# An encoder layer on Trainium2: output products of the position half moved into the attention units, and the attention half's first weights loaded early

## The chip, the cores and the metric

The kernel runs on one core of a Trainium2 chip (trn2). The metric is the device time of one execution in microseconds, as a median over several runs. Lower is better. The engines are called by these names: TensorE (PE, its weight loads PEld), VectorE (DVE), ScalarE (ACT), GpSimd (POOL) and SyncE (SP), which issues most of the DMAs.

## The reference

One encoder layer is applied to two batches of 512 tokens with 1024 columns. What matters here is the middle of the layer:

```python
h = x @ w_in                       # q | k | v | f
attn = windowed_gqa(q, k, v, rel_table, sink)     # 8 heads x 64 = 512 columns
four = fourier_mix(f, w_f)                        # 4 groups x 128 = 512 columns
mix = concatenate([rms_norm(attn, g_attn), rms_norm(four, g_four)]) @ w_o
x = layer_norm(ALPHA * x + mix, ln1_g, ln1_b)
x = layer_norm(ALPHA * x + conv_ffn(x, ...), ln2_g, ln2_b)
```

`rms_norm` divides each token's row by the root of its mean square and multiplies by a gain. The gain can be put into `w_o`, and the division is one factor per token, so the kernel multiplies first and scales each product of `w_o` on its way out of PSUM: by `rf[t]` (the "position half", from `four`) and by `ra[t]` (the "attention half", from `attn`).

## The kernel before, in words

The program is one instruction list per engine, written out by hand, with semaphores between the lists. Nothing is reordered: where an instruction waits, all that stands behind it on its engine waits too. A fp32 product is computed as three products of fp32r parts (`mm3`, lines 793 to 795): high by high, low by high, high by low. For each operand, ScalarE writes the high part (a copy to fp32r) and VectorE the low part (the difference).

**Attention.** There are 16 units, each one block of 128 queries of one batch and one group of four heads (`unit(n)`, from `PAIRS`). TensorE's loop over n issues the scores of unit n+2 (`scores`), the transposes of unit n's probabilities (`turn_probs`), and the product of unit n-1's probabilities with the values (`weigh_values`). VectorE adds the bias (`logits`) and makes low parts (`probs_low`), ScalarE does exponentials and high parts, GpSimd normalises (`normalise`). After every second unit a pair is complete: ScalarE copies the result to `mah` and squares it into `sqa` (`attn_high`), VectorE makes `mal` (`attn_low`), GpSimd adds the squares of the four heads in two steps into `sqA` (`attn_squares`, lines 722 and 724).

**The weights `w_o`.** They come in four parts p = 0 to 3: position half and attention half of the columns 0 to 511, then of 512 to 1023. SyncE loads them (`load_wo`), ScalarE and VectorE make the high and low parts with the gain (`wo_high`, `wo_low`, four each). For p = 0 they are placed after the units in `WO_UNITS`.

**The output products.** There are 16 groups g, each 128 tokens by 512 columns (`GROUPS`): first tokens t = 0 to 3 with the left columns, then the same with the right ones, then t = 4 to 7 with left and right. Each has a product of the position half (`out_four(g)`) and one of the attention half (`out_attn(g)`), of 4 x 3 matmuls of 512 columns. Before, `out_four(0)` stands at unit 14, `out_four(1)` at unit 15, and after the last unit come `weigh_values(15)`, `out_four(2)`, `out_attn(0)`, `attn_square_sums`, `out_attn(1)`, `out_attn(2)`; then g = 3 to 15 in turn. `attn_square_sums` is 16 matmuls with one column that sum `sqA` over channels; VectorE turns the sums to `va`, GpSimd `va` to `ra`.

**The way out.** VectorE's `out_add(g)` evicts the position product into `acc` (with a bias), adds the attention product (line 1582) and then raises `w_free`. A product may enter a PSUM bank again when `w_free` says that it is empty: `four_bank(g)` and `attn_bank(g)` give the banks, three each. Behind `out_add(0)` stands `wo_low(3)`, four instructions. When both column halves of a token block are done, the scaled input (`resid`, made by GpSimd, semaphore `x0_ready`) is added and the block is normalised.

TensorE then runs the two feed-forward products to the end of the kernel, the most of the span.

## Time and profile before

| | |
|---|---|
| median of 3 runs | 976.88 us (976.59 to 977.04) |
| the profiled execution | 977.38 us |
| its span | 975.6 us |
| TensorE busy | 953.8 us, 98% |
| VectorE busy | 789.5 us, 81% |
| ScalarE busy | 488.9 us, 50% |
| GpSimd busy | 276.3 us, 28% |
| mean granted clock of TensorE | 0.995 |

The span runs from the first to the last recorded instruction; the execution's time has 1.8 us more around it. All times inside the trace are microseconds from the span's start. Matmuls are pipelined: the next one starts before the last has ended, so starts are compared with starts, and 12 matmuls of one product start 0.23 us apart. A granted clock of 1.00 is 2.4 GHz, 0.50 is 1.2 GHz. An instruction is listed with the line that issues it, often that of a helper.

### The profile page before, as it was taken

What the parts mean: (1) busy time and instruction counts of PE and PEld (TensorE: products, weight loads), DVE (VectorE), ACT (ScalarE), POOL (GpSimd) and SP (SyncE); (2) the same over time, 40 slices, a digit from 0 to 9 for tenths busy, and PEclk for the clock granted to TensorE, in tenths of its full rate; (3) what the DMA queues carried; (4) which work ended last, traced back from release to release, by engine and by line L of the source; (5) the groups of instructions that cost most, each with busy time, mean ns of one, the idle gap of its engine ahead of it and who ended that gap; (6) DMA issues with size and microseconds to landing.
All of it is one profiled execution on the core that took longest, in us unless ns stands there. A gap on an engine that the chain in (4) does not pass through costs nothing.

```text
span 975.6 us, 12198 instructions
## 1 busy us (share of the span) xinstructions
PE 953.8 (98%) x4442; PEld 791.8 (81%) x4442; DVE 789.5 (81%) x1159; ACT 488.9 (50%) x740; POOL 276.3 (28%) x261
## 2 busy tenths in 40 slices
PE   7999999999999999999999999999999999999996
PEld 5888888788788788888888888888888878888885
DVE  6665587886586799888888888898978769997698
ACT  6574577897303664455445445544555565333200
POOL 2400327774860000001101100100000199790032
PEclk9999999999999999999999999999999999999999
DMA  8335145709131224554563654654526895564212
GB/s 312 97 66 173 39 115 185 247 1 269 76 130 44 86 66 110 130 149 115 123 173 91 146 144 105 155 136 120 140 77 239 343 350 189 193 234 174 110 66 108
DMA packets 110811, 142.08 MB, mean 146 GB/s; under 512 B 21163, under 2 KB 72319, under 8 KB 110752
## 3 DMA queue, kind: packets, MB, share of 16 engines
q1 hardware_dynamic: 104352, 129.69, 40.0%
q0 software_dynamic: 5184, 9.44, 7.1%
q10 hardware_dynamic: 1216, 2.17, 0.7%
q8 instruction: 36, 0.59, 0.3%
q14 instruction: 23, 0.19, 0.1%
HBM read 112.18 MB, written 47.97 MB: 164 GB/s over the span
## 4 chain that ended last, share of the span: by engine, by line
PE 82%; DVE 8%; DMA 3%; issue 3%; ACT 3%; SPq 1%; POOL 0%; DVEq 0%; ACTq 0%
PE ps L793 26%; PE ps L794 26%; PE ps L795 26%; DMA db_raw<-in_w_down 2%; DVE bn L1289 1%; DVE prob L1507 1%; DVE acc L1854 1%; ACT prob L2092 1%; DVE pTl L1286 1%; PE ps L1142 1%; PE ps L1013 1%; DMA acc<-in_x_prompt 1%; ACT pTh L1904 1%; PE ps L828 1%; DVE db_lo L1286 1%
## 5 line engine op out<-in xcount | busy, mean ns | idle before, releaser
L793 PE MATMUL ps<-db_hi,ga_hi 128*128 128x512 f32 x252 | 98.3, 390 | 1.0 <-DVE db_lo L1286 1.0
L795 PE MATMUL ps<-db_hi,ga_lo 128*128 128x512 f32 x252 | 98.1, 389 | 0.0
L794 PE MATMUL ps<-db_lo,ga_hi 128*128 128x512 f32 x252 | 98.1, 389 | 0.0
L793 PE MATMUL ps<-x1h,wa_hi 128*128 128x512 f32 x192 | 75.6, 394 | 0.0
L2213 ACT ACTIVATE hc<-U,taps 128x512 f32<-128x512 f32 x60 | 48.7, 813 | 53.6 <-DVE U L1689 41.4
L795 PE MATMUL ps<-x1h,w_lo 128*128 128x512 f32 x192 | 74.8, 389 | 0.0
L794 PE MATMUL ps<-x1l,wa_hi 128*128 128x512 f32 x192 | 74.7, 389 | 0.0
L1904 ACT ACTIVATE ga_hi<-ga_raw 128x1536 fp32r<-128x1536 f32 x21 | 31.3, 1490 | 66.8 <-DMA db_raw<-in_w_down 35.6
L2218 ACT ACTIVATE hc<-hc 128x512 f32<-128x512 f32 x44 | 27.9, 633 | 71.1 <-DVE hc L1706 71.1
L738 POOL TENSOR_TENSOR acc<-acc,gain_bc 128x1024 f32<-128x1024 f32 x12 | 37.9, 3158 | 83.5 <-ACT bias_bc L1904 83.5
L1286 DVE TENSOR_TENSOR ga_lo<-ga_raw,ga_hi 128x1536 fp32r<-128x1536 f32 x21 | 48.0, 2285 | 15.9 <-ACT ga_hi L1904 15.9
L793 PEld LDWEIGHTS ps<-db_hi,ga_hi 128*128 128x128 f32 x252 | 47.3, 188 | 11.6 <-ACT part_sum L1904 1.6
L794 PEld LDWEIGHTS ps<-db_lo,ga_hi 128*128 128x128 f32 x252 | 47.3, 188 | 9.8
L795 PEld LDWEIGHTS ps<-db_hi,ga_lo 128*128 128x128 f32 x252 | 47.3, 188 | 9.7
L1286 DVE TENSOR_TENSOR w_lo<-w_raw,wa_hi 128x512 fp32r<-128x512 f32 (+1 forms) x64 | 54.8, 883 | 0.0
L1904 ACT ACTIVATE wa_hi<-w_raw 128x1024 fp32r<-128x1024 f32 x44 | 46.4, 1062 | 16.3 <-DVE w_raw L1607 15.9
L765 POOL DMA_DIRECT2D ts_scratch<-ts_scratch x9 | 7.3, 811 | 154.7 <-DVE gated L1716 154.7
L761 POOL DMA_DIRECT2D ts_scratch<-in_w_down x9 | 7.6, 842 | 142.9 <-DVE gated L1718 142.9
L1904 ACT ACTIVATE U<-ps 128x512 f32<-128x512 f32 x60 | 35.6, 593 | 24.3 <-PE ps L795 24.2
L1702 DVE SCALAR_TENSOR_TENSOR hc<-U,taps,hc 128x511 f32<-128x511 f32 x60 | 43.1, 746 | 5.5 <-ACT hc L2213 5.5
L1706 DVE SCALAR_TENSOR_TENSOR hc<-U,taps,hc 128x511 f32<-128x511 f32 x60 | 43.3, 749 | 1.4
L2092 ACT ACTIVATE prob<-prob,negm 128x257 f32<-128x257 f32 (+1 forms) x64 | 35.9, 562 | 12.6 <-DVE negm L1507 12.5
(321 smaller groups left out, 2961.0 us busy)
## 6 DMA issues: line engine op xcount, KB each, us to landing
w_raw<-in_w_up SPq DMA_DIRECT2D x44, 512.0 KB, 4.8
ga_raw<-gs_scratch SPq DMA_DIRECT2D x21, 768.0 KB, 4.6
ts_scratch<-in_w_down SPq DMA_DIRECT2D x12, 768.0 KB, 14.8
gs_scratch<-gsum SPq DMA_DIRECT2D x9, 1024.0 KB, 4.5
db_raw<-ts_scratch SPq DMA_DIRECT2D x12, 768.0 KB, 5.9
db_raw<-in_w_down SPq DMA_DIRECT2D x9, 768.0 KB, 7.6
ts_scratch<-in_w_down POOLq DMA_DIRECT2D x18, 256.0 KB, 5.1
gs_scratch<-gated SPq DMA_DIRECT2D x9, 512.0 KB
```

Of the source, the lines that this page charges most:

```text
L738: chain.mark(pool.tensor_tensor(dst, dst, gain_bc[:], ALU.mult))
L793: pe.matmul(out, whi, xhi, start=start, stop=False, skip_group_check=onto)
L794: pe.matmul(out, whi, xlo, start=False, stop=False, skip_group_check=onto)
L795: return pe.matmul(out, wlo, xhi, start=False, stop=stop, skip_group_check=onto)
L828: last = pe.transpose(ps[:, x_bank(i), t * P:(t + 1) * P], acc[:, b * TB + t, k * P:(k + 1) * P], ident[:])
L1286: dve.tensor_tensor(out, full, f32(hi), ALU.subtract).then_inc(done, 1)
L1702: chain.mark(dve.scalar_tensor_tensor(out=hc[:, part, b, 1:SEQ], in0=src[:, 0:SEQ - 1], scalar=tap(v, part, 0), in1=hc[:, part, b, 1:SEQ], ...
L1706: dve.scalar_tensor_tensor(out=hc[:, part, b, 0:SEQ - 1], in0=src[:, 1:SEQ], scalar=tap(v, part, 1), in1=hc[:, part, b, 0:SEQ - 1], op0=AL ...
L1904: ins = act.activation(out, in_, ACT.Copy, scale=scale) if scale != 1.0 else act.activation(out, in_, ACT.Copy)
L2092: act.activation(prob[:, n % 3, j, 0:1 + width], prob[:, n % 3, j, 0:1 + width], ACT.Exp, bias=negm[:, n % 3, j:j + 1], scale=-1.0, accum_ ...
L2213: act.activation(hc[:, part, b, :], src, ACT.Identity, bias=taps[:, 1, col + 2 * FT:col + 2 * FT + 1], scale=taps[:, 0, col + 2 * FT:col + ...
L2218: act.activation(hc[:, 0, b, :], hc[:, 0, b, :], ACT.Gelu).then_inc(gelu_done, 1)
```

## The change

The third and fourth `wo_high`/`wo_low` of the first position half move to units 5 and 10. `wor0A`, the raw weights of the first attention half, gets another place in SBUF and is loaded when the logits of unit 13 are done, and its high and low parts are made two after unit 14 and two after unit 15. `out_four(0)` to `out_four(3)` stand at the end of units 12 to 15, behind the `weigh_values` there. Behind `weigh_values(15)` come `attn_square_sums` and `out_attn(0)` to `out_attn(3)`. The first two position products share bank 5; VectorE scales them into a new tile `ahead` (`early_four`, in units 13 and 14, semaphore `early_out`), and `out_add(0)` and `out_add(1)` add the attention product to it. The bias that they leave out is added by GpSimd to `resid` (512 columns, for t = 0 and 1). `wo_low(3)` moves from behind `out_add(0)` to behind `out_add(2)`. The banks of the position products change, and with them one wait before the first feed-forward products. Two semaphores, `f_hi` and `odd_out`, become one, `f_out`.

```diff
--- before.py
+++ after.py
@@ -69,7 +69,18 @@
 STAT_BLOCKS, NORM_BLOCKS = (2, 4, 5, 6), (3, 5, 6, 7)
 
 
-WO_UNITS = (3, 4, 10, 12)
+WO_UNITS = (3, 4, 5, 10)
+EARLY = 2
+
+
+def freq_count(n):
+
+    return n + 1 if n < 2 else 2 * n
+
+
+def odd_count(n):
+
+    return min(2 * n + 3, 16)
 
 
 def key_blocks(blk):
@@ -155,7 +166,7 @@
 
 
 def four_bank(g):
-    return (5, 2)[g] if g < 2 else (1, 2, 5)[(g + 1) % 3]
+    return 5 if g < EARLY else (5, 2, 1)[(g - EARLY) % 3]
 
 
 
@@ -278,11 +289,12 @@
     sqa = at("sqa", [P, GRP * P], F32, 69376)
     sqA = at("sqA", [P, NSEQ, SEQ], F32, 124672)
     resid = at("resid", [P, TB, D], F32, 87808)
+    ahead = at("ahead", [P, EARLY, 512], F32, 104192)
     woh0F = at("woh0F", [P, 4, 512], F32R, 52992)
     wor0F = at("wor0F", [P, 4, 512], F32, 61184)
     wol0F = at("wol0F", [P, 4, 512], F32R, 61184)
     woh0A = at("woh0A", [P, 4, 512], F32R, 204544)
-    wor0A = at("wor0A", [P, 4, 512], F32, 163584)
+    wor0A = at("wor0A", [P, 4, 512], F32, 0)
     wol0A = at("wol0A", [P, 4, 512], F32R, 163584)
     woh1F = at("woh1F", [P, 4, 512], F32R, 171776)
     wor1F = at("wor1F", [P, 4, 512], F32, 188160)
@@ -376,12 +388,12 @@
         set_hi, set_lo, ab_lo_done, sink_ready = [sem(n) for n in (
             "set_hi", "set_lo", "ab_lo_done", "sink_ready")]
 
-        bf_done, X_hi_done, X_lo_done, s1_ps, f_hi, f_lo, s2_ps, odd_out, four_out, mf_lo, sq_done, sqf_done, ss_ps, var_mix, rstd_mix = [sem(n) for n in (
-            "bf_done", "X_hi_done", "X_lo_done", "s1_ps", "f_hi", "f_lo", "s2_ps", "odd_out", "four_out", "mf_lo", "sq_done", "sqf_done", "ss_ps",
+        bf_done, X_hi_done, X_lo_done, s1_ps, f_out, f_lo, s2_ps, four_out, mf_lo, sq_done, sqf_done, ss_ps, var_mix, rstd_mix = [sem(n) for n in (
+            "bf_done", "X_hi_done", "X_lo_done", "s1_ps", "f_out", "f_lo", "s2_ps", "four_out", "mf_lo", "sq_done", "sqf_done", "ss_ps",
             "var_mix", "rstd_mix")]
 
-        s_ps, logit_done, sink_set, ex_done, p_ready, pt_ps, pt_hi, pt_lo, pv_done, o_sq, o_lo, sqa_done = [
-            sem(n) for n in ("s_ps", "logit_done", "sink_set", "ex_done", "p_ready", "pt_ps", "pt_hi", "pt_lo", "pv_done", "o_sq",
+        early_out, s_ps, logit_done, sink_set, ex_done, p_ready, pt_ps, pt_hi, pt_lo, pv_done, o_sq, o_lo, sqa_done = [
+            sem(n) for n in ("early_out", "s_ps", "logit_done", "sink_set", "ex_done", "p_ready", "pt_ps", "pt_hi", "pt_lo", "pv_done", "o_sq",
                              "o_lo", "sqa_done")]
 
         wo_hi, wo_lo, wf_ps, wa_ps, w_free, gb_ready, xn_ready, x0_ready, x1T_ps, y1_done, x1_lo = [sem(n) for n in (
@@ -509,8 +521,9 @@
             load_wo(0)
             for j in range(4 * (QUADS // CHUNK)):
                 start_weight_sum(j)
+            sp.wait_ge(logit_done, GRP * (UNITS - 2))
+            load_wo(1)
             sp.wait_ge(logit_done, GRP * UNITS)
-            load_wo(1)
             load_wo(2)
             sp.dma_start(gain_bc[:], ln_in_g.partition_broadcast(P)).then_inc(gb_in, 16)
             sp.dma_start(bias_bc[:], ln_in_b.partition_broadcast(P)).then_inc(gb_in, 16)
@@ -744,7 +757,12 @@
             pool.wait_ge(wo_lo, 16)
             for t in range(TB):
                 pool.wait_ge(xn_ready, t + 1)
-                pool.tensor_tensor(resid[:, t, :], resid[:, t, :], gain_bc[:], ALU.mult).then_inc(x0_ready, 1)
+                if t < EARLY:
+                    chain.mark(pool.tensor_tensor(resid[:, t, :], resid[:, t, :], gain_bc[:], ALU.mult))
+                    chain.settle()
+                    pool.tensor_tensor(resid[:, t, 0:512], resid[:, t, 0:512], bias_bc[:, 0:512], ALU.add).then_inc(x0_ready, 1)
+                else:
+                    pool.tensor_tensor(resid[:, t, :], resid[:, t, :], gain_bc[:], ALU.mult).then_inc(x0_ready, 1)
             for t in range(TB, TT):
                 pool.wait_ge(xn_ready, t + 1)
                 residual(acc[:, t, :])
@@ -1038,12 +1056,12 @@
                 b, tok = t // TB, slice(t % TB * P, (t % TB + 1) * P)
                 if g == 0:
                     pe.wait_ge(pt_lo, pt_before(12))
-                elif g == 1:
-                    pe.wait_ge(logit_done, 63)
-                elif g == 2:
-                    pe.wait_ge(logit_done, 64)
-                else:
-                    pe.wait_ge(w_free, max(g - 2, 2))
+                elif g <= EARLY:
+                    pe.wait_ge(early_out, g)
+                elif g <= EARLY + 2:
+                    pe.wait_ge(logit_done, g + 60)
+                else:
+                    pe.wait_ge(w_free, g - 2)
                 for k in range(4):
                     pe.wait_ge(wo_lo, 8 * h + k + 1)
                     last = mm3(ps[:, four_bank(g), :], mfh[b][:, k, tok], mfl[b][:, k, tok], woh[2 * h][:, k, :], wol[2 * h][:, k, :],
@@ -1057,8 +1075,10 @@
                     pe.wait_ge(pt_lo, pt_before(UNITS))
                     pe.wait_ge(logit_done, 64)
                     pe.wait_ge(o_lo, PAIRS.index((t % TB, b)) + 1)
-                elif g == 3:
-                    pe.wait_ge(o_lo, 8)
+                else:
+                    pe.wait_ge(w_free, g - 2)
+                    if g == 3:
+                        pe.wait_ge(o_lo, 8)
                 for k in range(4):
                     pe.wait_ge(wo_lo, 8 * h + 4 + k + 1)
                     last = mm3(ps[:, attn_bank(g), :], mah[b][:, k, tok], mal[b][:, k, tok], woh[2 * h + 1][:, k, :], wol[2 * h + 1][:, k, :],
@@ -1114,8 +1134,6 @@
             for n in range(UNITS):
                 if n == 1:
                     project(11, 1)
-                if n >= UNITS - 2:
-                    out_four(n - UNITS + 2)
                 for j in range(GRP):
                     if n + 2 < UNITS:
                         scores(n + 2, j)
@@ -1123,10 +1141,11 @@
                         turn_probs(n, j - 1)
                 if n:
                     weigh_values(n - 1)
+                if n >= UNITS - 4:
+                    out_four(n - UNITS + 4)
             weigh_values(UNITS - 1)
-            out_four(2)
+            attn_square_sums()
             out_attn(0)
-            attn_square_sums()
             out_attn(1)
             out_attn(2)
 
@@ -1143,7 +1162,8 @@
                 last.then_inc(x1T_ps, 1)
 
             for g in range(3, 16):
-                out_four(g)
+                if g > EARLY + 1:
+                    out_four(g)
                 for k in X1_BLOCKS.get(g, ()):
                     turn_x1(0, k)
                 out_attn(g)
@@ -1204,6 +1224,7 @@
             pe.wait_ge(w_free, 14)
             for k in range(KT):
                 plain(0, 0, k, k == 0, k == KT - 1)
+            pe.wait_ge(w_free, 15)
             for k in range(KT):
                 turn_x1(1, SEQ1[k])
                 plain(0, 1, k, k == 0, k == KT - 1)
@@ -1440,7 +1461,7 @@
             wi_low(15)
 
             def freq_low(n):
-                dve.wait_ge(f_hi, n + 1)
+                dve.wait_ge(f_out, freq_count(n))
                 lo_part(Fl[:], ps[:, n % 2, :], Fh[:], f_lo)
 
             def four_mix(n):
@@ -1448,7 +1469,7 @@
 
 
                 y, even, odd = mixed[n % 2], ps[:, 6 + n % 2, 0:256], odd_rows[n % 2][:]
-                dve.wait_ge(odd_out, n + 1)
+                dve.wait_ge(f_out, odd_count(n))
                 if n >= 2:
                     dve.wait_ge(sq_done, n - 1)
                 dve.tensor_tensor(by_freq(y[:, 0:256]), by_class(even), by_class(odd), ALU.add).then_inc(four_out, 1)
@@ -1518,6 +1539,14 @@
                 cols = slice(blk * P, (blk + 1) * P)
                 lo_part(mal[b][:, :, cols], ps[:, 6 + e % 2, :].rearrange("p (j q) -> p j q", j=GRP), mah[b][:, :, cols], o_lo)
 
+            def early_four(g):
+
+                t, h = GROUPS[g]
+                dve.wait_ge(wf_ps, g + 1)
+                if g == 0:
+                    dve.wait_ge(rstd_mix, 1)
+                dve.tensor_scalar(ahead[:, g, :], ps[:, four_bank(g), :], rf[:, t:t + 1], None, ALU.mult).then_inc(early_out, 1)
+
             def wo_low(p, k):
                 dve.wait_ge(wo_hi, 4 * p + k + 1)
                 gain = V_GMIX + (4 if p % 2 == 0 else 0) + k
@@ -1544,6 +1573,8 @@
                 for j in range(GRP):
                     if n + 2 < UNITS:
                         logits(n + 2, j)
+                    if n >= UNITS - 3 and n < UNITS - 3 + EARLY and j == 0:
+                        early_four(n - UNITS + 3)
                     if n == 1 and j == 1:
                         proj_low(11)
                     if j == 1 and n >= 4 and n % 2 == 0:
@@ -1554,8 +1585,9 @@
                         probs_low(n, j - 1)
                 if n == UNITS - 1:
                     attn_low(UNITS // 2 - 2)
-                    for k in range(4):
-                        wo_low(1, k)
+                if n >= UNITS - 2:
+                    for k in range(2):
+                        wo_low(1, 2 * (n - UNITS + 2) + k)
             attn_low(UNITS // 2 - 1)
             for k in range(4):
                 wo_low(2, k)
@@ -1567,10 +1599,13 @@
                 cols = slice(512 * h, 512 * h + 512)
                 dve.wait_ge(wf_ps, g + 1)
                 if g == 0:
-                    dve.wait_ge(rstd_mix, 1)
+                    dve.wait_ge(early_out, EARLY)
                     dve.wait_ge(rstd_mix, 2)
+                elif g == EARLY:
                     dve.wait_ge(gb_ready, 1)
-                if t < TB:
+                if g < EARLY:
+                    pass
+                elif t < TB:
                     chain.mark(dve.scalar_tensor_tensor(out=acc[:, t, cols], in0=ps[:, four_bank(g), :], scalar=rf[:, t:t + 1],
                                                         in1=bias_bc[:, cols], op0=ALU.mult, op1=ALU.add))
                 else:
@@ -1580,7 +1615,7 @@
                 dve.wait_ge(wa_ps, g + 1)
                 chain.settle()
                 dve.scalar_tensor_tensor(out=acc[:, t, cols], in0=ps[:, attn_bank(g), :], scalar=ra[:, t:t + 1],
-                                         in1=acc[:, t, cols], op0=ALU.mult, op1=ALU.add).then_inc(w_free, 1)
+                                         in1=ahead[:, g, :] if g < EARLY else acc[:, t, cols], op0=ALU.mult, op1=ALU.add).then_inc(w_free, 1)
                 if done_group(t) == g + 1:
                     dve.wait_ge(w_free, g + 1)
                     if t < TB:
@@ -1662,7 +1697,7 @@
 
             for g in range(16):
                 out_add(g)
-                if g == 0:
+                if g == 2:
                     for k in range(4):
                         wo_low(3, k)
                 for t in range(TT):
@@ -2033,13 +2068,13 @@
                 act.wait_ge(s1_ps, n + 1)
                 if n:
                     act.wait_ge(s2_ps, n)
-                copy(Fh[:], ps[:, n % 2, :], f_hi)
+                copy(Fh[:], ps[:, n % 2, :], f_out)
 
             def odd_high(n):
                 act.wait_ge(s2_ps, n + 1)
                 if n >= 2:
                     act.wait_ge(four_out, 3 * (n - 1))
-                copy(odd_rows[n % 2][:, 1:256], ps[:, 2 + n % 2, 1:256], odd_out)
+                copy(odd_rows[n % 2][:, 1:256], ps[:, 2 + n % 2, 1:256], f_out)
 
             def four_high(n):
                 b, g = divmod(n, FG)
@@ -2133,9 +2168,9 @@
                     attn_high(n // 2 - 1)
                 if n in WO_UNITS:
                     wo_high(0, WO_UNITS.index(n))
-                elif n == UNITS - 1:
-                    for k in range(4):
-                        wo_high(1, k)
+                elif n >= UNITS - 2:
+                    for k in range(2):
+                        wo_high(1, 2 * (n - UNITS + 2) + k)
             attn_high(UNITS // 2 - 1)
 
             def residual_norm(t):
```

## Rows read from the trace of the kernel before

**Rows 1.** The page's busy time of each engine, share of the span, and instructions
```profile
PE 953.8 (98%) x4442; PEld 791.8 (81%) x4442; DVE 789.5 (81%) x1159; ACT 488.9 (50%) x740; POOL 276.3 (28%) x261
```

**Rows 2.** Waits of TensorE: who waited for whom, total us, times, longest
```profile
PE ps L999 <- DVE negm L1507: 2.5, 6, 0.7
PE ps L793 <- DVE acc L1582: 2.3, 1, 2.3
PE ps L793 <- DVE db_lo L1286: 1.0, 1, 1.0
```

**Rows 3.** Timeline of TensorE: start us, us, instruction, idle before it
```profile
230.43 0.39 PE L795 MATMUL ps<-pTh,vzl 128*128 128x512 f32 x1
230.65 0.39 PE L793 MATMUL ps<-woh0F,mfh 128*128 128x512 f32 x1
...
233.37 0.39 PE L793 MATMUL ps<-woh0A,mah 128*128 128x512 f32 x1
...
236.10 1.84 PE L1074 MATMUL ps<-ones,sqA 128*128 128x1 f32 x16
...
243.15 0.39 PE L795 MATMUL ps<-woh0A,mal 128*128 128x512 f32 x1
245.89 0.80 PE L793 MATMUL ps<-woh0F,mfh 128*128 128x512 f32 x1 [2.35 <-DVE acc L1582]
...
253.01 0.39 PE L793 MATMUL ps<-woh1F,mfh 128*128 128x512 f32 x1
```

**Rows 4.** Windows of TensorE: stretch, us, busy, instructions, granted clock, DMA share, GB/s
```profile
205.00:209.00 4.00, 3.76 (x25) 1.00 0.00 0
209.00:213.00 4.00, 4.00 (x26) 1.00 0.01 4
245.90:249.10 3.20, 3.20 (x8) 0.50 0.79 314
249.10:253.00 3.90, 3.90 (x18) 0.99 0.01 4
```

**Rows 5.** Timeline of VectorE, in two stretches
```profile
185.34 0.69 DVE L1286 TENSOR_TENSOR pTl<-ps,pTh 128x512 fp32r<-128x512 f32 x1 [0.39 <-ACT pTh L1904]
...
240.92 0.75 DVE L1582 SCALAR_TENSOR_TENSOR acc<-ps,ra,acc 128x512 f32<-128x512 f32 x1
241.59 2.73 DVE L1524 SCALAR_TENSOR_TENSOR wol1A<-wor1A,vec,woh1A 128x512 fp32r<-128x512 f32 x4
...
245.08 0.75 DVE L1582 SCALAR_TENSOR_TENSOR acc<-ps,ra,acc 128x512 f32<-128x512 f32 x1
```

**Rows 6.** Timeline of ScalarE, in two stretches
```profile
178.32 0.71 ACT L2113 ACTIVATE woh0F<-wor0F,vec 128x512 fp32r<-128x512 f32 x1
...
232.03 0.61 ACT L1904 ACTIVATE mah<-ps 128x512 fp32r<-128x512 f32 x1
232.50 0.62 ACT L2107 ACTIVATE sqa<-ps 128x512 f32<-128x512 f32 x1
```

**Rows 7.** Timeline of GpSimd, in two stretches
```profile
182.89 0.46 POOL L724 TENSOR_TENSOR sqA<-sqa 128x128 f32<-128x128 f32 x1
...
233.20 0.74 POOL L722 TENSOR_TENSOR sqa<-sqa 128x256 f32<-128x256 f32 x1 [1.77 <-ACT sqa L2107]
234.02 0.87 POOL L724 TENSOR_TENSOR sqA<-sqa 128x128 f32<-128x128 f32 x1
238.22 1.65 POOL L735 TENSOR_TENSOR ra<-va,half_neg 128x8 f32<-128x8 f32 x1 [3.33 <-DVE va L1563]
244.55 9.44 POOL L747 TENSOR_TENSOR resid<-resid,gain_bc 128x1024 f32<-128x1024 f32 x4 [4.68 <-DVE wol1A L1524]
```

**Rows 8.** DMA issues from 205 to 345 us: KB each, median us to landing
```profile
wor0A<-in_w_o SPq DMA_DIRECT2D x2, 512.0 KB, 5.8
...
wor1A<-in_w_o SPq DMA_DIRECT2D x2, 512.0 KB, 13.1
```

## The prediction, before the change was run

> **What bounds the kernel now.** I read the page's busy times first: TensorE is busy for 98% of the span, so a change of 0.1% or more must alter what TensorE waits for or the clock that it runs at [rows 1]. The list of TensorE's waits comes second: apart from the first DMA it sits idle for a few short stretches only, and the longest of them, 2.3 us at L793, ends with an instruction of VectorE at L1582 [rows 2]. No wait behind it is over 1.0 us, so what is won or lost there should reach the end of the kernel at its full size. The timeline of TensorE shows where this wait lies: the last matmul of `out_attn(2)` starts at 243.15, and `out_four(3)` starts at 245.89 [rows 3]. The windows show its second price: the granted clock is 0.50 (1.2 GHz) for the 3.2 us behind the gap, with 8 matmuls in it, and 0.99 after it, with 18 in 3.9 us [rows 4].
>
> Why TensorE waits there: `out_four(3)` waits for `w_free` 2, which VectorE gives at the end of `out_add(1)`. Between `out_add(0)` and `out_add(1)` VectorE does the four low parts of `wo_low(3)`, 2.73 us in a row [rows 5].
>
> **What the removed wait is worth.** A product of 12 matmuls takes 233.37 - 230.65 = 2.72 us at full clock. Without a wait and a slow clock, `out_attn(3)` would be over 2 x 2.72 after 243.15 + 0.23 = 243.38, at 248.82; the product after it starts at 253.01 instead [rows 3]. So 253.01 - 248.82 = 4.2 us are to be had: 2.5 us of waiting and 1.7 us of clock. In the new order `out_four(3)` stands in unit 15. Four attention products then follow each other; the fourth needs only `w_free` 1. I count -4.2.
>
> **The new wait.** In the new order `attn_square_sums` stands directly behind `weigh_values(15)`. It needs `sqa_done` 8, `o_sq` 8 and `o_lo` 8, and they come from the result of that very product. The way is: ScalarE copies the product to `mah` and squares it into `sqa`, and GpSimd adds the squares in two steps. In the trace of before this chain starts at 232.03 and ends at 234.02 + 0.87 = 234.89, so it takes 2.86 us [rows 6, 7]. There it costs nothing, since TensorE is busy with `out_four(2)` and `out_attn(0)` until the sums start at 236.10 [rows 3]. After the change that cover is gone: `out_four(3)` is already done, `out_attn(0)` stands behind the sums. TensorE could issue 0.23 us after the start of its last matmul, and that matmul ends after 0.39 (230.43, the last of `weigh_values(15)`) [rows 3]: 0.16 us more. With 0.05 for each of two hand-overs the wait costs 0.16 + 0.10 + 2.86 = 3.1 us. The end from below is a second GpSimd addition of 0.46 us, as at 182.89, instead of 0.87: 2.7 us [rows 7]. The end from above is 3.3 us. I take 3.1, since the same ScalarE and VectorE work (`wo_high(2)`, `wo_low(2)`) follows the chain as before. The Trainium skill ("SBUF — State Buffer", on what makes the engines contend) says that a VectorE instruction with two SBUF inputs and a GpSimd instruction that reads SBUF exclude each other; that is how `wo_low` could stretch this addition. By that rule alone, with no `wo_low` beside this addition, the sum below would be +0.6, and with one it stays at +1.0.
>
> **The clock behind the new wait.** An idle stretch of 2.35 us was followed by 3.2 us at 1.2 GHz [rows 2, 4]. The new one is longer, so I expect the same drop and the same loss, 1.7 us. From below it is 0 (the clock does not fall), from above 3.4 us (it stays low twice as long).
>
> **Moved weight halves.** `WO_UNITS` puts the third `wo_high`/`wo_low` of the position half from unit 10 to 5, and the fourth from 12 to 10. Unit 10 keeps one such pair. In units up to 11 TensorE waits for the ScalarE and VectorE zigzag, so the added pair at unit 5 counts there: a `wo_high` keeps ScalarE busy for 0.71 us (178.32) [rows 6]. VectorE's `pTl` at 185.34, in the unit in question, already waits 0.39 us for ScalarE [rows 5], so nearly the whole of it goes through; I take 0.6. From about 209 on TensorE itself sets the pace: it is busy for 3.76 of 4 us in the window before and for all of the next [rows 4]. Short gaps that a window doesn't resolve may take up a little there, and I choose 0.2 of the 0.24 that the earlier window lacks. I count +0.4, with 0 and +0.7 as ends. What is won at unit 12, where the pair leaves ScalarE and VectorE, is worth nothing, because TensorE is the bound there.
>
> **Moved products.** `out_four(0)` to `out_four(3)` need the same 48 matmuls wherever they stand: 0 on TensorE. `out_four(0)` pushes the scores of unit 15 back by 2.7 us. The chain from them to `turn_probs(15)` (logits, exponentials, normalisation) stays covered, because behind them TensorE has `out_four(1)` and `out_four(2)` to do that stood later before, 2 x 2.72 us. `early_four` adds two evictions to VectorE, of about 0.75 us each (as L1582) [rows 5]; the second waits for `wf_ps` 2, with `attn_low(5)` and the low parts of unit 14 queued behind it. These are needed for `weigh_values(14)`, some 6 us of TensorE work later, so I count 0; without that cover it would be 0.75. `out_add(0)` and `out_add(1)` lose their first instruction in return.
>
> **Later steps.** With the sum below, `out_attn(3)` ends at 253.0 + 1.0 = 254.0 and `out_attn(4)` starts a product later, at 256.7. `wo_low(3)` now stands behind `out_add(2)`, which ends 0.8 us after `out_attn(2)`, at 254.0 - 2.7 + 0.8 = 252.1; its first part is there at 252.8, its last at 254.8. GpSimd waits for the last and so starts on `resid` at 254.8 instead of 244.55, four tiles in 9.44 us, so 2.4 a tile, and now half an addition more (1.2) for the first two [rows 7]: the first is ready at 258.4. VectorE asks for it behind `out_attn(4)` and its eviction, at 256.7 + 2.7 + 0.8 = 260.2. So 0, with 1.8 us of cover for VectorE, and about two groups more before TensorE would feel it. The DMAs: `wor0A` goes out when the logits of unit 13 are done, about 212, and with 5.8 us to landing [rows 8] it is there long before unit 14 ends. The other loads have 1 MB less ahead of them; `wor1A` took 13.1 us from its issue [rows 8], which now lies near 226, and VectorE needs it at 252. The new order of the semaphores `f_out` asks for no more than before, and the wait for `w_free` 15 before the second `plain` column has `out_attn(15)` and the first column in front of it. All 0. `w_free` 1 needs GpSimd's `ra`, which ends 238.22 + 1.65 - 236.10 = 3.8 us after the sums' start [rows 3, 7], and `out_attn(0)`, which ends 1.8 + 2.7 + 1.7 (slow clock) = 6.2 after it; with the eviction 7.0 us, where `out_attn(3)` comes 11.6 after it.
>
> **The sum.** -4.2 + 3.1 + 1.7 + 0.4 = +1.0 us. The profiled execution took 977.38 us (span 975.6 and 1.8 around it), 0.5 above the median of the three runs; the difference is taken over to the median: 976.88 + 1.0 = 977.9 us.
>
> **The rivals.**
>
> *The clock does not fall.* The new gap could be spread so that full clock is kept. Then the 1.7 of the new order are saved: -0.7 us, 976.2. For it speaks that TensorE is dense on both sides of the gap; against it, that a shorter gap in the same state was followed by 0.50. Chance 0.12.
>
> *The clock stays low for twice as long (slower).* Behind the old gap stood dense matmuls of 512 columns. Behind the new one stand the 16 matmuls of the square sums with one column each, 1.84 us at full clock [rows 3]. If these do not bring the clock back, it stays at 1.2 GHz through the first attention products, and the loss is 3.4 instead of 1.7: +2.7 us, 979.6. It decides from the point at which a second stretch of 3.2 us at 0.50 follows. Against it speaks that the sums keep weight loads going. Chance 0.24. The Trainium skill ("TensorE: Matmul & The Clock Gate", "What's actually happening") says that the slow state is the default and that activity releases it; whether one-column matmuls are activity enough, no row here shows.
>
> *The wait isn't there.* If the inputs of the sums were ready in time, the change would do what its order suggests: -4.2 + 0.4 = -3.8 us, 973.1. That needs the chain of 2.86 us to be hidden, and nothing stands between `weigh_values(15)` and the sums. Together with a gain that I don't see (denser units 12 to 15, at most 2 x 0.2) I give everything below -2 us 0.12.
>
> *Late weights or late tiles.* `wo_low(3)` or GpSimd's tiles come too late: only from 4 us (weights) or some 13 us (tiles) on. Chance 0.04, worth +2 or more.
>
> **How the numbers follow.** Two times of this kernel differ measurably from 0.2% on, 1.95 us. The forecast (one slow stretch, 977.9, itself 977.1 to 978.4 by the ends of its first and last terms: -4.2 + 2.7 + 1.7 + 0 and -4.2 + 3.3 + 1.7 + 0.7) has 0.48. Within 0.2% lie the forecast and the first rival, 0.60; slower are the long slow clock and the late weights, 0.28; faster 0.12. The lower end of the range is the case without a drop and with the small ends, -4.2 + 2.7 + 0 = -1.5, the upper one the long slow clock: 975.3 to 979.8 leaves about 0.2 outside.
>
> **What the profile would show.** TensorE's wait at L793 for VectorE's L1582 is gone; in its place one of about 2.8 us stands before the first matmul of the square sums (`ones`, `sqA`), released by GpSimd's addition. The clock is near 0.5 for 3 us from there, and the 16 matmuls take about 3.4 us. `out_four(0)` starts at about 216 and follows the values of units 11 to 14. The end of `out_attn(3)` lies at about 254 instead of 253. I'm wrong if the chain behind `weigh_values(15)` is shorter than 2.4 us, if the clock holds, or if a wait appears between units 5 and 11 that is longer than the moved pair.

## The result, and the profile after

The changed kernel takes 987.87 us (median of 4 runs, 986.73 to 988.96), the kernel before in the same comparison 976.74 us (4 runs, 975.69 to 977.04). The ratio is 1.0113, with a 95% interval of 1.0100 to 1.0125. The prediction was 977.9 with a range up to 979.8 and 0.28 for slower: it was wrong by 10 us. The profiled execution took 988.96 us with a span of 987.1, against 975.6 before; 11.5 us have to be found.

The page's busy times of the changed kernel come first, to be held against [rows 1]:

```profile
PE 957.5 (97%) x4442; PEld 794.1 (80%) x4442; DVE 793.6 (80%) x1159; ACT 488.2 (49%) x740; POOL 280.4 (28%) x263
```

TensorE is busy 3.7 us longer for the same 4442 matmuls, so part of the loss is a slower clock; the other 7.8 us are waits. The list of TensorE's waits in the changed kernel (who waited for whom, total us, times, longest) says which, below the first DMA, which is in both kernels:

```profile
PE ps L1161 <- DVE acc L1324: 4.9, 1, 4.9
PE ps L1017 <- DVE negm L1528: 3.1, 6, 1.1
PE ps L1094 <- POOL sqA L737: 2.9, 1, 2.9
```

The wait at L793 for L1582 in [rows 2] is gone. The wait before the square sums (L1094) is there with 2.9 us, as forecast. A third one of 4.9 us stands at L1161, which is in `turn_x1`: no step of the prediction has it. The timeline of TensorE (start, us, instruction, idle before it) gives the places, to be read against [rows 3]:

```profile
236.62 0.39 PE L813 MATMUL ps<-pTh,vzl 128*128 128x512 f32 x1
239.90 2.72 PE L1094 MATMUL ps<-ones,sqA 128*128 128x1 f32 x16 [2.88 <-POOL sqA L737]
242.48 0.77 PE L811 MATMUL ps<-woh0A,mah 128*128 128x512 f32 x1
...
247.72 0.40 PE L811 MATMUL ps<-woh0A,mah 128*128 128x512 f32 x1
...
255.90 0.39 PE L811 MATMUL ps<-woh1F,mfh 128*128 128x512 f32 x1
...
291.04 0.39 PE L813 MATMUL ps<-woh0F,mfl 128*128 128x512 f32 x1
296.36 1.09 PE L1161 MATMUL ps<-ident,acc 128*128 128x128 f32 x4 [4.94 <-DVE acc L1324]
...
302.34 0.39 PE L811 MATMUL ps<-woh1F,mfh 128*128 128x512 f32 x1
...
305.11 0.60 PE L1161 MATMUL ps<-ident,acc 128*128 128x128 f32 x4
```

The last matmul of `weigh_values(15)` starts at 236.62 and could be followed at 236.85. The square sums start at 239.90, `out_attn(0)` at 242.48, `out_attn(1)` at 247.72, and `out_four(4)` at 255.90 instead of 253.01. So up to there the change costs 2.9 us. The second gap lies between 291.27 and 296.36, just before the first transposes of group 10. The windows of TensorE (stretch, us, busy, instructions, granted clock, DMA share, GB/s) show a slow clock behind each gap, as [rows 4] did behind the old one:

```profile
236.60:239.90 3.30, 0.41 (x3) 1.00 0.56 161
240.90:247.70 6.80, 6.80 (x21) 0.50 1.03 413
...
291.40:296.30 4.90, 0.02 (x1) 0.92 0.27 107
296.40:301.20 4.80, 4.80 (x14) 0.50 0.29 114
```

Behind the first gap the clock is 0.50 for 6.8 us, twice as long as in [rows 4]. The sums take 2.72 instead of 1.84 us and `out_attn(0)` 247.72 - 242.48 = 5.24 instead of 2.86 (the product behind the sums in the kernel before, from 237.80 to 240.66): 0.9 + 2.4 = 3.3 us lost, where the prediction had 1.7. Behind the second gap it is 0.50 until 302.34; the four transposes and the 12 matmuls behind them take 302.34 - 296.36 = 5.98 us, and 291.57 - 288.37 = 3.20 in the kernel before, so 2.8 us.

What the sums waited for is the chain behind `weigh_values(15)`, here on ScalarE and then on GpSimd:

```profile
237.05 0.60 ACT L1939 ACTIVATE mah<-ps 128x512 fp32r<-128x512 f32 x1 [2.63 <-PE ps L813]
237.54 0.59 ACT L2142 ACTIVATE sqa<-ps 128x512 f32<-128x512 f32 x1
```

```profile
238.21 0.73 POOL L735 TENSOR_TENSOR sqa<-sqa 128x256 f32<-128x256 f32 x1 [3.29 <-ACT sqa L2142]
239.02 0.82 POOL L737 TENSOR_TENSOR sqA<-sqa 128x128 f32<-128x128 f32 x1
...
242.90 1.65 POOL L748 TENSOR_TENSOR ra<-va,half_neg 128x8 f32<-128x8 f32 x1 [3.06 <-DVE va L1595]
257.01 2.40 POOL L761 TENSOR_TENSOR resid<-resid,gain_bc 128x1024 f32<-128x1024 f32 x1 [12.46 <-DVE wol1A L1553]
259.49 1.29 POOL L763 TENSOR_TENSOR resid<-resid,bias_bc 128x512 f32<-128x512 f32 x1
...
263.22 2.15 POOL L763 TENSOR_TENSOR resid<-resid,bias_bc 128x512 f32<-128x512 f32 x1
...
294.81 0.55 POOL L662 TENSOR_TENSOR rstd<-ve,half_neg 128x1 f32<-128x1 f32 x1
```

From 237.05 to 239.84 this chain takes 2.8 us (2.86 in [rows 6, 7]); GpSimd's second addition is 0.82 us. Then GpSimd stands still for 12.46 us, until `wo_low(3)` is done, and starts on `resid` at 257.01 instead of 244.55 [rows 7]. The two bias halves take 1.29 + 2.15 = 3.4 us. From there to 294.81 it never pauses: its queue holds the rest of `resid`, and then, for each of t = 4 to 7, a product and an addition (`residual`) with one `rstd` of the first blocks behind them. The `rstd` at 294.81 is the fourth. The same queue before the change had a pause in this stretch, and the fourth `rstd` ran 12.8 us earlier:

```profile
262.49 0.56 POOL L649 TENSOR_TENSOR rstd<-ve,half_neg 128x1 f32<-128x1 f32 x1 [3.67 <-DVE ve L1299]
...
282.04 1.01 POOL L649 TENSOR_TENSOR rstd<-ve,half_neg 128x1 f32<-128x1 f32 x1
```

VectorE's instructions in the changed kernel, `wo_low(3)` and the normalisation that waits for the fourth `rstd`:

```profile
254.05 2.73 DVE L1553 SCALAR_TENSOR_TENSOR wol1A<-wor1A,vec,woh1A 128x512 fp32r<-128x512 f32 x4
...
295.40 0.81 DVE L1324 TENSOR_SCALAR acc<-acc,mv,rstd 128x1024 f32<-128x1024 f32 x1 [1.23 <-POOL rstd L662]
```

TensorE's transposes at 296.36 wait for this normalisation (L1324), which ends at 296.21. Before the change the same two steps, VectorE's L1303 and TensorE's L1142, had room between them:

```profile
284.08 0.80 DVE L1303 TENSOR_SCALAR acc<-acc,mv,rstd 128x1024 f32<-128x1024 f32 x1
```

```profile
288.37 0.60 PE L1142 MATMUL ps<-ident,acc 128*128 128x128 f32 x4
...
294.29 0.60 PE L1142 MATMUL ps<-ident,acc 128*128 128x128 f32 x4
```

VectorE was done at 284.88 and TensorE came at 288.37: 3.5 us of cover. Now VectorE is 296.21 - 284.88 = 11.3 us later and TensorE only 2.9, so 11.3 - 3.5 - 2.9 = 4.9 us of waiting, which is the row of L1161. The loss in this execution up to the next transposes is then 2.9 + 4.9 + 2.8 = 10.6 us; their starts, 305.11 and 294.29, are 10.8 us apart, of the 11.5 us. Nearly all of the rest is one short wait much later, which the kernel before does not have, at 799 us:

```profile
PE ps L811 <- ACT part_sum L1939: 0.6, 1, 0.6
```

It comes and goes between the executions whatever the kernel (0.5 us in that of e8, below, none in those of e5, e9 and e10), so it isn't tied to the change.

### The profile page after: what moved, and what is told of

Its sections match the earlier page's. It is cut to its first block, busy times and chain, and to the rows that moved or that the text cites. A ratio compares the mean times of both kernels' runs of the same rounds, so it can differ in the third digit from the quotient of the medians.

```text
span 987.1 us, 12213 instructions
## 1 busy us (share of the span) xinstructions
PE 957.5 (97%) x4442; PEld 794.1 (80%) x4442; DVE 793.6 (80%) x1159; ACT 488.2 (49%) x740; POOL 280.4 (28%) x263
## 4 chain that ended last, share of the span: by engine, by line
PE 81%; DVE 6%; POOL 4%; ACT 3%; issue 3%; DMA 2%; SPq 0%; DVEq 0%; POOLq 0%; ACTq 0%
PE ps L811 26%; PE ps L813 26%; PE ps L812 26%; DMA db_raw<-in_w_down 2%; DVE bn L1310 1%; ACT prob L2127 1%; POOL acc L753 1%; POOL acc L751 1%; DVE acc L1889 1%; DVE prob L1528 1%; DVE pTl L1307 1%; PE ps L1161 1%; ACT pTh L1939 1%; DMA acc<-in_x_prompt 1%; PE ps L846 1%
```

## The experiments

The edits are given against the changed kernel unless a sentence says otherwise. Each ratio is to the kernel before, run on the same chip; its medians there were 976.73 to 976.86 us.

**e1_low_parts_first: `wo_low(3)` back behind `out_add(0)`.**

```diff
-                if g == 2:
+                if g == 0:
                     for k in range(4):
                         wo_low(3, k)
```

> The changed kernel with the four low parts wo_low(3) back behind out_add(0) instead of out_add(2); nothing else. Theory A (two new waits of TensorE, each with a slow clock behind it): GpSimd can start on resid at about 251.5 us instead of 257.0, so its chain of additions and rstd ends some 5.5 us earlier, the wait of 4.9 us before the first transposes of x1 is gone and with it the 2.8 us of slow clock behind it: 7.7 us less than the changed kernel, about 980 us. The wait of 2.9 us before the square sums stays. Rival B (not the start of GpSimd but its two added bias halves, or its contention with VectorE, make it late): the wait stays for the greater part, at most 3 us less.

Measured: 979.28 us, ratio 1.0024 (1.0013 to 1.0035). The move of these four instructions costs 987.87 - 979.28 = 8.6 us of the 11.1. The wait at L1161 is gone, that of the sums stays at 2.9. GpSimd's timeline in this run:

```profile
250.54 2.42 POOL L761 TENSOR_TENSOR resid<-resid,gain_bc 128x1024 f32<-128x1024 f32 x1 [6.38 <-DVE wol1A L1553]
...
288.50 0.55 POOL L662 TENSOR_TENSOR rstd<-ve,half_neg 128x1 f32<-128x1 f32 x1
```

It starts 6.5 us sooner and reaches the fourth `rstd` 6.3 us sooner than in the changed kernel, which is more than the 4.9 us that TensorE waited there. The profiled executions differ by more than the medians, 988.96 - 979.33 = 9.6 us: this wait, the 2.8 of the clock behind it, and about half of the 3.3 behind the sums, since in this execution one slow stretch follows them, not two. Little cover is left: VectorE's normalisation ends at 289.90, and TensorE comes at 290.05.

**e2_sums_behind_product: the sums one product later.**

```diff
             weigh_values(UNITS - 1)
-            attn_square_sums()
             out_attn(0)
+            attn_square_sums()
             out_attn(1)
```

> The changed kernel with the square sums behind out_attn(0) instead of before it; nothing else. Theory A: the product covers 2.7 of the 3.0 us, so the wait and the slow clock of two stretches (3.4 us) go, TensorE is 6.2 us ahead at out_four(4); GpSimd starts 6.8 us earlier, but TensorE then asks 6.2 us earlier too, so the wait before the transposes of x1 stays at 4 to 5 us with its slow clock: about 6.5 us less, 981 us. Rival C (the clock isn't lost by this wait): only about 3 us less.

Measured: 981.68 us, ratio 1.0049 (1.0032 to 1.0065), so 6.2 us are won back, near 2.7 + 3.3 = 6.0. TensorE's waits from 205 us on in this run:

```profile
PE ps L1161 <- DVE acc L1324: 4.9, 1, 4.9
...
PE ps L1094 <- POOL sqA L737: 0.2, 1, 0.2
```

One product of 2.72 us covers the chain but for 0.2 us, and the late wait is untouched. So the two waits have two causes. In this run no slow stretch follows the sums.

**e3_both: the edits of e1 and e2 together.**

> Both edits at once. Theory A: no wait at the sums; GpSimd starts at about 247.5 us, the normalised tile 3 is there at about 286.7 where TensorE asks at about 285.2, a wait of 1 to 2 us: 975.5 us, or up to 978 if the clock still falls there. Rival B: 979 to 982 us.

Measured: 976.22 us, ratio 0.9992 (0.9983 to 1.0002). The two edits explain the whole loss: without both there is no difference from the kernel before that can be measured. A large wait is nowhere. But the 4.2 us that the new order was to bring aren't there either, and the windows of TensorE show a part of why:

```profile
239.50:242.30 2.80, 2.63 (x20) 1.00 0.97 372
243.30:246.70 3.40, 3.40 (x9) 0.50 1.03 420
```

The clock falls to 0.50 some 1 us behind the sums, though TensorE was idle for only 0.17 us in the stretch before (2.80 - 2.63). That takes back 1.7 us.

**e4_filled_wait: 26 transposes of the identity (results not used) in the place of the wait.**

```diff
             weigh_values(UNITS - 1)
+            keep_clock(26)
             attn_square_sums()
```

> The changed kernel with 26 transposes of the identity (into a free bank, their result unused) between weigh_values(15) and the square sums: TensorE works through the wait, the wait for GpSimd stays. Theory A with the clock as a price of its own: the sums take 1.7 instead of 2.6 us and out_attn(0) 2.7 instead of 5.2 us, 3.4 us less in all, 984.5 us; the wait before the transposes of x1 stays. Rival C (the slow stretch isn't the wait's doing): no difference to the changed kernel.

Measured: 987.09 us, ratio 1.0097 (1.0077 to 1.0116). The expectation was missed. The wait is filled, and still the windows show the drop:

```profile
236.60:240.30 3.70, 3.68 (x30) 1.00 0.45 132
...
242.90:246.50 3.60, 3.60 (x10) 0.55 1.02 419
```

It is one slow stretch of 3.6 us instead of 6.8, but the median is within the spread of the changed kernel's. One of the four executions took 983.67 us, near what was expected; the trace is that of another one, of 987.44, so what was different there isn't known. The idle time before the sums is not what alone brings the clock down: in the traced execution it fell without it.

**e5_units_alone: in the kernel before, only `WO_UNITS = (3, 4, 5, 10)`.**

> The kernel before with WO_UNITS (3, 4, 5, 10) and nothing else: one wo_high/wo_low pair more among the units that VectorE and ScalarE pace. Theory A, from the trace of the changed kernel (weigh_values(5) 0.4 us later than before, weigh_values(6) 1.0 us later): +0.6 us, 977.4 us. Rival: it is absorbed at units 12 and 13, no measurable difference.

Measured: 977.55 us, ratio 1.0008 (0.9999 to 1.0017): 0.8 us, which can't be told from none. Its trace has the effect at the place where it was expected; TensorE's timeline in unit 5:

```profile
187.51 0.45 PE L999 MATMUL ps<-kh,q 128*128 128x384 f32 x1 [1.07 <-DVE negm L1507]
```

In the kernel before, the same matmul started at 186.62 with 0.48 us idle ahead of it: 0.6 more wait, as the prediction took.

**e6_no_bias_halves: the changed kernel without GpSimd's two bias additions.** The left half of t = 0 and 1 lacks its bias in this kernel.

```diff
-                    chain.mark(pool.tensor_tensor(resid[:, t, :], resid[:, t, :], gain_bc[:], ALU.mult))
-                    chain.settle()
-                    pool.tensor_tensor(resid[:, t, 0:512], resid[:, t, 0:512], bias_bc[:, 0:512], ALU.add).then_inc(x0_ready, 1)
+                    pool.tensor_tensor(resid[:, t, :], resid[:, t, :], gain_bc[:], ALU.mult).then_inc(x0_ready, 1)
```

> The changed kernel without the two additions of the bias to resid on GpSimd (t = 0 and 1, left half; the bias is left out of the result there). Theory A (what counts is all GpSimd work ahead of the fourth rstd, and its start): the two took 1.29 + 2.15 = 3.4 us, so the wait of 4.9 us before the transposes of x1 shrinks to 1.5: 3.4 us less, 984.5 us, and up to 2.8 us less again if the clock then stays up. Rival D (only the late start counts, the additions hide in GpSimd's pauses): no difference.

Measured: 983.43 us, ratio 1.0073 (1.0059 to 1.0087), 4.4 us less than the changed kernel. TensorE's late wait is 2.3 us:

```profile
PE ps L1159 <- DVE acc L1322: 2.3, 1, 2.3
```

In this execution no slow clock follows it (1.00), which is worth 2.8 us more. But behind the same wait of 2.9 us before the sums the clock is low for longer than in the changed kernel (6.8 us):

```profile
239.50:249.80 10.30, 9.35 (x30) 0.50 0.96 385
```

From the start of the sums to `out_four(4)` this execution takes 257.65 - 240.45 = 17.2 us, the changed kernel 255.90 - 239.90 = 16.0. So 2.6 + 2.8 - 1.2 = 4.2 of the 4.4 us are found. GpSimd's queue is what the late wait hangs on: `wo_low(3)` stands where it stood, and less work on GpSimd shortens it.

**e7_earlier_gpsimd: e3, and GpSimd waits for 12 low parts instead of 16** (for `wo_low(2)`, not `wo_low(3)`).

```diff
-            pool.wait_ge(wo_lo, 16)
+            pool.wait_ge(wo_lo, 12)
```

> Both orders corrected (low parts wo_low(3) behind out_add(0), square sums behind out_attn(0)), and GpSimd waits for 12 low parts instead of 16 before it starts on resid. Theory A: GpSimd starts at about 246 instead of 248.2 us; TensorE already waits for nothing there, so the time stays at 976.2, less at most 0.5. If the wait were still a hidden part of it, 1 to 2 us less.

Measured: 975.61 us, ratio 0.9993 (0.9984 to 1.0002), no different from e3 by their intervals. GpSimd starts on `resid` at 244.59 instead of e3's 248.22. TensorE's waits from 205 us on have one new row:

```profile
PE ps L811 <- DVE acc L1617: 0.6, 1, 0.6
```

It is `out_attn(4)`, which waits for `out_add(1)`, in the way in which L793 did before the change, for 0.6 us instead of 2.3. `out_add(1)` stands behind `wo_low(3)`, and these four instructions of VectorE now take three times as long:

```profile
243.95 8.12 DVE L1553 SCALAR_TENSOR_TENSOR wol1A<-wor1A,vec,woh1A 128x512 fp32r<-128x512 f32 x4
```

In e3 they take 2.73 us, and GpSimd starts behind them; here GpSimd works on `resid` at the same time (and the same four take 8.13 us in e9, 7.39 in e10). So an earlier GpSimd is not simply worth nothing: it gives cover to the `rstd` and takes time from VectorE's low parts.

**e8_low_parts_one_later: the kernel before with `wo_low(3)` one group later, and nothing else.**

```diff
-                if g == 0:
+                if g == 1:
                     for k in range(4):
                         wo_low(3, k)
```

> The kernel before with wo_low(3) behind out_add(1) instead of out_add(0), and nothing else. If the gap of 2.5 us before out_four(3) with its slow clock of 1.7 us comes from these four instructions, w_free 2 is there at about 243.3 us, just as TensorE asks for it: 4.2 us less, 972.6 us. GpSimd then starts 1.5 us later, within the 3.6 us that tile 3 is early and the 3.7 us that GpSimd waits in between. Rival: GpSimd's lateness or another wait takes it back, 975 to 977 us.

Measured: 973.66 us, ratio 0.9972 (0.9962 to 0.9982). This is the lowest median of the study (e9, below, is within its interval), faster than both kernels, with one number changed. VectorE's timeline has the two instructions in their new order, `out_add(1)` ahead of the low parts:

```profile
242.69 0.75 DVE L1582 SCALAR_TENSOR_TENSOR acc<-ps,ra,acc 128x512 f32<-128x512 f32 x1
243.36 2.73 DVE L1524 SCALAR_TENSOR_TENSOR wol1A<-wor1A,vec,woh1A 128x512 fp32r<-128x512 f32 x4
```

In [rows 5] the low parts stood ahead of the second L1582. TensorE's timeline, against 245.89 and 253.01 of [rows 3]:

```profile
243.64 0.40 PE L793 MATMUL ps<-woh0F,mfh 128*128 128x512 f32 x1
...
249.10 0.39 PE L793 MATMUL ps<-woh1F,mfh 128*128 128x512 f32 x1
```

`out_four(3)` starts 2.25 us sooner and `out_four(4)` 3.9, since the clock stays up too. And GpSimd, which pays for it with a later start, 246.32 instead of 244.55:

```profile
246.32 9.47 POOL L747 TENSOR_TENSOR resid<-resid,gain_bc 128x1024 f32<-128x1024 f32 x4 [6.20 <-DVE wol1A L1524]
...
281.56 0.55 POOL L649 TENSOR_TENSOR rstd<-ve,half_neg 128x1 f32<-128x1 f32 x1
```

Its fourth `rstd` comes at 281.56, against 282.04 before. The pause of 3.67 us in its queue took up the delay. The whole kernel wins 2.7 to 3.1 us of the 3.9; in the profiled execution the difference is the late wait for `part_sum`, which costs 0.7 us there.

**e9_units_later: e7 with `WO_UNITS = (3, 4, 10, 11)`.**

> The kernel of e7_earlier_gpsimd with WO_UNITS (3, 4, 10, 11) instead of (3, 4, 5, 10): the pair that lay at unit 5 goes back among the units where TensorE sets the pace. If the moved pair costs 0.6 to 0.8 us, as e5_units_alone lets one expect, the time is that much below e7: 975.0 us. Rival: the pair costs as much at unit 11, no difference.

Measured: 974.81 us, ratio 0.9980 (0.9972 to 0.9989), 0.8 less than e7, as expected, though the two ran on different chips and their intervals overlap a little. The moved pair of e5 has the same size with the other sign.

**e10_low_parts_second: e9 with `wo_low(3)` behind `out_add(1)`.**

> As e9_units_later, but with wo_low(3) behind out_add(1) instead of out_add(0). In e7 TensorE waited 0.6 us for VectorE's w_free behind these four instructions; that wait goes: 974.4 us, 0.6 below e9. GpSimd's start does not depend on them here. Rival: TensorE's other gaps take it back, equal to e9. If the early position products of the change were worth anything beyond the removed gap, this version would come out below the 973.7 us of e8_low_parts_one_later; by theory A it does not, since its square sums still wait 0.2 us and the TensorE work is the same.

Measured: 975.87 us, ratio 0.9986 (0.9977 to 0.9995). The expectation was missed by 1.5 us. The wait of 0.6 us that e7 had is gone, but the profiled execution has a slow stretch behind the sums, in these windows of TensorE:

```profile
238.00:240.00 2.00, 1.83 (x17) 1.00 1.04 397
240.00:243.40 3.40, 3.40 (x10) 0.52 1.00 408
```

That execution took 974.61 us and the profiled one of e9 975.82, but they differ by 2.2 us before the attention units begin: an early group of transposes starts at 28.91 us in e9 and at 26.68 in e10. From there to the last matmul (965.76 and 964.53) e10 takes 1.0 us longer, which is the slow stretch less the wait. Whether the other executions of e10 have the stretch, no trace shows. It isn't a better kernel than e8, with much more change.

## Why the prediction was wrong, step by step

**The step that failed** is the paragraph on later steps, which ends in "All 0". It had the start of GpSimd nearly right (254.8 by its sum, 257.01 in the trace: TensorE itself was later) and then followed only the first thing that comes out of it, the first tile of `resid` for `out_add` (`x0_ready`). The small instructions further down the same queue were not looked at. The fourth `rstd` stands behind four tiles of `resid`, two bias halves, the four products and four additions of t = 4 to 7, and three other `rstd`; VectorE's normalisation waits for it, and TensorE's transposes of group 10 wait for that. The cover at that place was 3.5 us, and a row of the trace of before could have shown it. The prediction called it "about two groups more before TensorE would feel it" and its rival on late tiles set in only from "some 13 us (tiles) on". The delay of GpSimd was 12.5 us and the extra work 3.4. Shown by e1 (moving `wo_low(3)` back removes the wait and 8.6 us), by e6 (2.6 us less wait with 3.4 us less work in the queue) and by e2, where it stays alone.

**The term that was mis-sized** is the clock: 1.7 us in the sum, 3.3 in the profiled execution. The rival "stays low for twice as long" is what that execution shows, with 6.8 us at 0.50. Its reason isn't shown: in e1 the same wait of 2.9 us stands before the same sums, and there is one stretch of about 3.5 us. e6 has this wait too, with 10.3 us at 0.50 (17.2 us to `out_four(4)` where the changed kernel took 16.0). With one stretch and without the late wait, the prediction's sum is what it said, +1.0; e1 is that case. Its profiled execution takes 969.25 - 27.65 = 941.60 us from an early group of transposes to the last matmul, that of the kernel before 967.30 - 26.86 = 940.44, so +1.2. Its median is 2.4 us above that of the kernel before in the same comparison (979.28 and 976.86); what the other executions had more, no trace shows.

**What held.** The new wait: 3.1 predicted, 239.90 - 236.85 = 3.05 measured, with a chain of 2.8 us; e2 shows that a product in front of the sums covers it. The removed wait and its clock: 4.2 predicted, 3.9 in e8's trace. The moved pair: 0.6 at unit 5, in e5's trace too. Moved products at 0: no new wait appears in units 11 to 15. Up to `out_four(4)` the terms add up: `weigh_values(5)` starts 0.4 us late (184.56 against 184.17, before any edit can bite), then 0.6 for the pair, 3.0 for the wait, 3.3 for the clock and -4.2: +3.1, where 2.9 was measured.

**GpSimd's second addition** took 0.82 us, near the 0.87 that the sum had from [rows 7], with `wo_low(2)` beside it on VectorE from 238.77 on. By the rule that the prediction took from the Trainium skill ("SBUF — State Buffer", on what makes the engines contend) it would be short only without `wo_low` beside it; no run here had it so at this place.

**What stays open.** Why the clock falls behind the sums in some executions and not in others, below. And single executions start unevenly: the same early transposes start at 26.86 us in the kernel before, at 27.73 in the changed one and between 26.68 and 28.91 in the experiments. The 0.4 us above are what is left of the 0.9 between the two, since from 165 to 170 us the granted clock was 0.77 in the kernel before and 1.00 in the changed one. So a difference of 1 us between the ends of two traces proves nothing by itself.

## What to carry to other kernels

When an instruction moves down a queue, list every queue that waits for it, and in each follow not only its next product but the small results far behind it (a `rstd` of 128 x 1), with the cover that each has in the trace of before. When a wait is caused by two neighbours in one queue, exchange these two first: it took one number here, and it gave 2.7 us where the larger rearrangement lost 11. A result that TensorE needs from three other engines costs the whole chain if it is asked for directly behind the matmul that starts it; one product in between left 0.2 us of it.

## What the runs showed of the hardware that was not expected

The clock can fall with hardly any idle time. In e3 it was 0.50 for 3.4 us with 0.17 us idle before it, in e10 0.52 for 3.4 us (again 0.17), and in e4 0.55 for 3.6 us although the gap was filled with transposes. In each of these the 16 one-column matmuls of the sums came just before. In the profiled executions of e2, e5, e7, e8, e9 and of the kernel before they came too, and there it stayed up behind them. The same wait of 2.9 us before the sums was followed by 3.5 us at 0.50 in e1, by 6.8 in the changed kernel and by 10.3 in e6. Behind the late gap of 4.9 us it fell in the changed kernel, in e2 and in e4, and behind that of 2.3 us in e6 it did not, where one of 2.35 us in the kernel before was followed by 0.50. So two gaps of nearly the same length went either way. The Trainium skill ("TensorE: Matmul & The Clock Gate", "What's actually happening") says that the slow state is the default and that activity releases it; no run here took the sums out or made them wider, so whether they have to do with the drops behind them wasn't shown. For a prediction it means that a term of 1.7 us for a clock stretch is uncertain by its own size, both ways.

VectorE and GpSimd can slow each other strongly. The four low parts of `wo_low(3)` (two inputs in SBUF) took 2.73 us in e3, where GpSimd started on `resid` behind them, and 8.12 us in e7, where that work ran beside them; of GpSimd's tiles of 1024 columns the second took 2.86 us in e7 and 2.41 in e3.
